# Both halves of every weight slot made by GpSimd, the lower one over the raw slot

**Profiler page.** One profiled execution on the slowest core, in us unless ns is written; L12 is line 12 of the kernel. 1 busy time (PEld: TensorE's weight loads), 2 busy tenths in 40 slices (PEclk: granted clock), 3 DMA queues, 4 the chain that ended last, 5 costly groups with the idle time before them and its releaser, 6 DMA issues. The chain is left out here.

```text
span 2921.6 us, 29179 instructions
## 1 busy us (share of the span) xinstructions
PE 2566.1 (88%) x10346; PEld 1886.6 (65%) x10346; DVE 1233.8 (42%) x1867; ACT 973.2 (33%) x1663; POOL 847.2 (29%) x348
## 2 busy tenths in 40 slices
PE   3788987898988799899999889959999989988997
PEld 3556643676644576577788677737756778867775
DVE  5582266312375333612422774235163053186622
ACT  3342243222573144323122352223432122236222
POOL 2232200332101242034334333413303333443341
PEclk8898776998898899999999999979999989999998
DMA  3122100222100131022123222312202322322230
GB/s 134 51 65 60 56 0 0 65 80 65 51 1 16 57 100 60 29 87 94 58 80 101 72 80 78 96 45 80 87 1 87 87 80 65 101 80 80 80 101 29
DMA packets 51969, 192.49 MB, mean 66 GB/s; under 512 B 6144, under 2 KB 6144, under 8 KB 51200
## 3 DMA queue, kind: packets, MB, share of 16 engines
q1 hardware_dynamic: 50400, 186.43, 20.5%
q10 hardware_dynamic: 1440, 4.30, 0.4%
HBM read 188.61 MB, written 2.10 MB: 65 GB/s over the span
## 5 line engine op out<-in xcount | busy, mean ns | idle before, releaser
L334 POOL TENSOR_TENSOR ring<-raw_ring,ring 128x1024 fp32r<-128x1024 f32 x344 | 847.0, 2470 | 2024.0 <-ACT ring L771 2023.2
L372 PE MATMUL proj<-h,ring 128*128 128x512 f32 (+1 forms) x1600 | 659.7, 412 | 117.8 <-DVE h L1100 89.2
L373 PE MATMUL proj<-h,ring 128*128 128x512 f32 (+1 forms) x1600 | 638.6, 399 | 0.0
L374 PE MATMUL proj<-h,ring 128*128 128x512 f32 (+1 forms) x1600 | 637.6, 398 | 0.0
L771 ACT ACTIVATE ring<-raw_ring 128x1024 fp32r<-128x1024 f32 x344 | 356.7, 1056 | 503.1 <-PE proj L372 442.9
L372 PEld LDWEIGHTS proj<-h,ring 128*128 128x128 f32 x1600 | 312.7, 195 | 213.2 <-issue 60.1
L373 PEld LDWEIGHTS proj<-h,ring 128*128 128x128 f32 x1600 | 314.2, 196 | 68.2 <-issue 6.5
L374 PEld LDWEIGHTS proj<-h,ring 128*128 128x128 f32 x1600 | 313.2, 196 | 66.0
L372 PE MATMUL proj<-y,ring 128*128 128x512 f32 x752 | 300.5, 400 | 40.1 <-ACT state L839 22.3
L373 PE MATMUL proj<-y,ring 128*128 128x512 f32 x752 | 294.7, 392 | 0.0
L374 PE MATMUL proj<-y,ring 128*128 128x512 f32 x752 | 294.6, 392 | 0.0
(11 more groups left out here) (219 smaller groups left out, 3245.5 us busy)
## 6 DMA issues: line engine op xcount, KB each, us to landing
raw_ring<-stream SPq DMA_DIRECT2D x344, 512.0 KB, 3.6
x<-x_in SPq DMA_DIRECT2D x1, 2048.0 KB, 14.1
rows<-rows_in ACTq DMA_DIRECT2D x2, 1024.0 KB, 4.9
out<-x SPq DMA_DIRECT2D x1, 2048.0 KB, 6.3
memraw<-mem_in SPq DMA_DIRECT2D x1, 1024.0 KB, 6.8
rot<-tables_in ACTq DMA_DIRECT2D x2, 512.0 KB, 4.1
const<-const_in SPq DMA_DIRECT2D x1, 513.0 KB, 3.5
ws<-ws_in ACTq DMA_DIRECT2D x2, 256.0 KB, 5.1
```

The costliest lines, as they stand in the source:

```text
L334: nc.gpsimd.tensor_tensor(ring[:, r, 1, :], raw_ring[:, r, :], ring[:, r, 0, :].bitcast(FP32), ALU.subtract).then_inc(split_lower, 1)
L372: first_ = nc.tensor.matmul(o, lhsT[:, 0, :], rhs[:, 0, :], start=start, stop=False)
L373: nc.tensor.matmul(o, lhsT[:, 0, :], rhs[:, 1, :], start=False, stop=False)
L374: return first_, nc.tensor.matmul(o, lhsT[:, 1, :], rhs[:, 0, :], start=False, stop=stop)
```

**Timings so far.**

| | before |
|---|---|
| median of the runs | 2923.58 us |
| span of the profiled execution | 2921.6 us |
| TensorE matmul busy | 2566.1 us (88%) |
| VectorE busy | 1233.8 us (42%) |
| ScalarE busy | 973.2 us (33%) |
| GpSimd busy | 847.2 us (29%), 348 instructions |
| mean DMA rate | 66 GB/s |

**Computes.**

```python
h = rms_norm(x, b_norm[j])
proj = h @ b_w_in[j]
...
x = x + y @ b_w_out[j]
...
merged = (jax.nn.sigmoid(g_a) * (y_a @ w_proj_a[l])
          + jax.nn.sigmoid(g_b) * (y_b @ w_proj_b[l])
          + jax.nn.sigmoid(g_c) * (y_c @ w_proj_c[l]))
x = x + rmsnorm(merged @ w_out[l], post_norm_g[l])
```

**Patch.** GpSimd makes both halves: it waits for the raw slot, copies it with rounding into `upper`, and subtracts into `lower`. `lower` and `raw_ring` are the same memory, so the subtraction writes over the raw slot, and the next transfer into it waits until TensorE has released the slot (`slots_used`) instead of until GpSimd has read it. ScalarE no longer touches weights. GpSimd's loop is unrolled into 344 copies and 344 subtractions. The products are the same, with operands passed as pairs.

```diff
-    raw_ring = sb("raw_ring", [P, RING, SLOT])
-    ring = sb("ring", [P, RING, 2, SLOT], FP32R)
+    upper = sb("upper", [P, RING, SLOT], FP32R)
+    at_lower = cursor[0]
+    lower = sb("lower", [P, RING, SLOT], FP32R)
+    raw_ring = place("raw_ring", at_lower, [P, RING, SLOT])
...
-                sp.wait_ge(split_lower, g * RING + (r + 1 - RING))
+                sp.wait_ge(slots_used, g * RING + (r + 1 - RING))
                 sp.dma_start(raw_ring[:, r, :], src).then_inc(arrived[r], 16)
...
     def pool_program(pool):
-        with pool.Fori(0, SLOTS // RING) as g:
-            for r in range(RING):
-                pool.wait_ge(split_upper, g * RING + (r + 1))
-                nc.gpsimd.tensor_tensor(ring[:, r, 1, :], raw_ring[:, r, :], ring[:, r, 0, :].bitcast(FP32),
-                                        ALU.subtract).then_inc(split_lower, 1)
+        for p in range(SLOTS):
+            r = p % RING
+            pool.wait_ge(arrived[r], 16 * (p // RING + 1))
+            nc.gpsimd.tensor_copy(upper[:, r, :], raw_ring[:, r, :]).then_inc(split_upper, 1)
+            pool.wait_ge(split_upper, p + 1)
+            nc.gpsimd.tensor_tensor(lower[:, r, :], raw_ring[:, r, :], upper[:, r, :].bitcast(FP32),
+                                    ALU.subtract).then_inc(split_lower, 1)
...
-        def upper(p, S, l):
-
-            b_ = 0 if S is first else NF
-            shift = (lambda v, n: v) if S is first else (lambda v, n: l * n + v)
-            act.wait_ge(arrived[p % RING], shift(16 * ((b_ + p) // RING + 1), 16 * NL // RING))
-            if b_ + p >= RING:
-                act.wait_ge(slots_used, shift(b_ + p + 1 - RING, NL))
-            nc.scalar.activation(ring[:, p % RING, 0, :], raw_ring[:, p % RING, :], ACT.Copy)\
-                .then_inc(split_upper, 1)
-
-        def feed(S, l, upto):
-
-            n = NF if S is first else NL
-            for p in range(fed.get(S, 0), min(upto, n)):
-                upper(p, S, l)
-                fed[S] = p + 1
-
         def next_job(S, C):
-            j = C.next("job")
-            feed(S, C.l, S.plan["released", S.section, j] + RING)
-            return j
+            return C.next("job")
```

More of the change, by code:

```diff
@@ L172, in sb @@
         return place(name, at, shape, dt)
-    raw_ring = sb("raw_ring", [P, RING, SLOT])
-    ring = sb("ring", [P, RING, 2, SLOT], FP32R)
+    at_ring = cursor[0]
+    upper = sb("upper", [P, RING, SLOT], FP32R)
+    at_lower = cursor[0]
+    lower = sb("lower", [P, RING, SLOT], FP32R)
+    raw_ring = place("raw_ring", at_lower, [P, RING, SLOT])
     x = sb("x", [P, KT, SEQ])
@@ L347, in slot @@
             def slot(self, name):
-                return ring[:, self.at[name] % RING, :, :]
+                r = self.at[name] % RING
+                return lambda a, b: (upper[:, r, a:b], lower[:, r, a:b])
             def need(self, name):
@@ L370, in products, with both @@
         def products(o, lhsT, rhs, start, stop):
-            first_ = nc.tensor.matmul(o, lhsT[:, 0, :], rhs[:, 0, :], start=start, stop=False)
-            nc.tensor.matmul(o, lhsT[:, 0, :], rhs[:, 1, :], start=False, stop=False)
-            return first_, nc.tensor.matmul(o, lhsT[:, 1, :], rhs[:, 0, :], start=False, stop=stop)
+            first_ = nc.tensor.matmul(o, lhsT[0], rhs[0], start=start, stop=False)
+            nc.tensor.matmul(o, lhsT[0], rhs[1], start=False, stop=False)
+            return first_, nc.tensor.matmul(o, lhsT[1], rhs[0], start=False, stop=stop)
+        def both(src, tile, a, b):
+            return src[:, tile, 0, a:b], src[:, tile, 1, a:b]
         def release(S, W, j, ins):
@@ L401, in full @@
             s = W.slot(name)
-            job(S, C, W, [(name, s[:, :, k * P:k * P + P], src[:, k, :, 0:cols], key(k) if key else None)
+            job(S, C, W, [(name, s(k * P, k * P + P), both(src, k, 0, cols), key(k) if key else None)
                           for k in range(KT)], cols)
@@ L423, in tokens @@
                             pe.wait_ge(*S.after(*key(tile)))
-                        begun, ins = products(o, src[:, tile, :, b * P:b * P + P], s[:, :, k * width:k * width + width],
+                        begun, ins = products(o, both(src, tile, b * P, b * P + P), s(k * width, k * width + width),
                                               n == 0 and k == 0, n == len(slots) - 1 and k == per - 1)
@@ L448, in group @@
                         pe.wait_ge(*S.after(*key(k)))
-                    begun, ins = products(token_bank(j0 + b, b)[:, :], s[:, :, k * P:k * P + P], src[:, k, :, :],
+                    begun, ins = products(token_bank(j0 + b, b)[:, :], s(k * P, k * P + P), both(src, k, 0, SEQ),
                                           k == 0, k == KT - 1)
@@ L660, in up @@
                     s = W.slot(f"up{(n0 + k) // 8}")
-                    pairs.append((f"up{(n0 + k) // 8}", s[:, :, (n0 + k) % 8 * P:(n0 + k) % 8 * P + P],
-                                  y[:, first_in_ + k, :, :], None))
+                    pairs.append((f"up{(n0 + k) // 8}", s((n0 + k) % 8 * P, (n0 + k) % 8 * P + P),
+                                  both(y, first_in_ + k, 0, SEQ), None))
                 job(S, C, W, pairs)
@@ L696, in out_and_merge @@
                         w = W.slot(f"{s}.proj{n // 8}")
-                        pairs.append((f"{s}.proj{n // 8}", w[:, :, n % 8 * P:n % 8 * P + P], y[:, k, :, :],
+                        pairs.append((f"{s}.proj{n // 8}", w(n % 8 * P, n % 8 * P + P), both(y, k, 0, SEQ),
                                       ("y", s, k) if d == 0 else None))
@@ L730, in pe_program @@
                         w = W.slot(f"lg{(at + k) // 8}")
-                        pairs.append((f"lg{(at + k) // 8}", w[:, :, (at + k) % 8 * P:(at + k) % 8 * P + P], y[:, GATE_BLOCKS[n][0], :, :],
+                        pairs.append((f"lg{(at + k) // 8}", w((at + k) % 8 * P, (at + k) % 8 * P + P), both(y, GATE_BLOCKS[n][0], 0, SEQ),
                                       ("xc", GATE_BLOCKS[n][0])))
@@ L754, in act_program @@
     def act_program(act):
-        fed = {}
         loaded = [None]
@@ L905, in act_program @@
         S, C = first, Counts()
-        feed(S, None, RING - 1)
         act.wait_ge(consts_loaded, 16 * N_CONSTS)
@@ L961, in act_program @@
             S, C = layer, Counts(l)
-            fed[S], loaded[0] = 0, None
+            loaded[0] = None
             act.dma_start(lcol[:, :], layer_in[l, :, :]).then_inc(cols_loaded, 16)
             act.dma_start(rot[:, :, :], tables_in).then_inc(cols_loaded, 16)
-            feed(S, l, RING - 1)
             for n in range(QR + KVR):
@@ L1037, in act_program @@
                      bias=lc("b_x", t))
-            feed(S, l, S.plan["released", S.section, C.n["job"]] + RING)
             tables()
```

**Forecast.** TensorE was taken as the bound, busy 88% of the span where the change acts. The terms 23 + 8 + 4 + 5 - 10 = +30 us gave 2954 us; the prediction was 2952 us, range 2918 to 2980 us.

**After the run.** Slower: a run takes 3.3% more time than it did.

The changed kernel takes 3019.98 us (median of 4 runs, 3015.05 to 3021.06) against 2923.39 us for the one before (4 runs, 2922.19 to 2923.84): ratio 1.033, 95% interval 1.0315 to 1.0345, so 96.6 us slower.

The account below looks back on a forecast made before the run.

Parts of the forecast that it names:

- refill of a freed slot: Weight ring: filling a freed slot goes from 3.5 to 7.4 us, 3.8 us more, as the transfer waits for the release.
- The copy: GpSimd, per weight slot: rounding copy taken as 1.3 us, between ScalarE's 1.06 us and GpSimd's two-input 2.47 us.
- The two other ways that it named: Whole kernel: about 2910 us if GpSimd fills earlier without ScalarE's roundings; some 2985 us if copy costs as much as subtraction.
- starts of the four-slot groups: Six groups using four slots interleaved: the fourth is freed only as the group starts; 6 x 3.8 = 23 us lost.
- their ends: Ends of the six four-slot groups: slots are freed only there; perhaps another 8 us lost.
- other slots: Uneven slots of the last branch and short slots of the memory part: 4 us lost.
- VectorE held up: VectorE beside GpSimd's longer busy time: operations slow down, little of it on the path; 5 us lost.
- ScalarE's relief: ScalarE: 1.06 us per slot, 357 us in all, taken off; only about 10 us counted as gained on the path.
- The strongest way to the other side: Weight slots: TensorE waited for ScalarE's late roundings, GpSimd fills earlier; about 2910 us; chance of faster overall 0.17.
- GpSimd's copy might cost as much as the subtraction: GpSimd, per slot: 4.9 us in all, time some 2985 us; no chance of its own, slower overall 0.72.

**Why the kernel got slower, and why the forecast of it was too small.**

The main cause is the overlay. The lower half is written over the raw slot, so a transfer can start only once TensorE has let the slot go, and no raw data waits ready behind the ring. With the raw slots in memory of their own, and GpSimd still making both halves, the kernel took 2947.0 us against 3020.0 us: 73 of the 96.6 us. With the overlay kept and two more slots it took 2956.7 us, 63 us less than the changed kernel. The 24 us that stay with the raw slots apart are a net: GpSimd's copy holds VectorE up, and that costs more than taking the roundings off ScalarE gives back.

Point by point:

- The direction and the mechanism were right: slower, because the refill of a freed slot has the 3.6 us transfer in it, and because four slots used in turn leave no slot ahead. The refill was put at 7.4 us; the trace has 7.75 us from the DMA issue to the end of the subtraction. The copy was put at 1.3 us and took 1.11 us.
- The forecast was 2952 us, at most 2980 us; measured were 3020 us, so a rise of 97 us where 29 were expected. The range missed. (The terms summed to +30 us, 2954 us. The two other ways that it named, 2910 and 2985 us, both lay outside its own range.)
- The refill waits were put at 23 us for the starts of the four-slot groups, 8 us for their ends and 4 us for other slots, 35 us in all. Measured were 19.8, 16.8 and 8.7 us, 45 us in all. The ends were put at half of what they cost: all six lost, up to 3.6 us each, also where other work of TensorE stands between the group and the next slot.
- The step that failed most was left out of the sum: what a wait does to TensorE's clock. After a wait of 4.80 us the granted clock stood at 0.50 (1.2 GHz) until 5 us after the slot was full. Compared matmul by matmul with the kernel before, the pace (the distances between starts where TensorE doesn't wait) cost 33.8 us; with the raw slots apart 6.2 us, with six slots nothing. So some 28 us belong to the refill waits, more than half as much as the waits themselves. (The changed kernel compared directly with the one with raw slots apart gives 23 us; how a matmul beside a wait is counted makes the difference.) The Trainium skill, "TensorE: Matmul & The Clock Gate", section "What's actually happening", has an idle array fall to 1.2 GHz; the trace agrees, 1.00 before and 0.50 after the wait.
- VectorE held up was put at 5 us, and ScalarE's relief at 10 us gained: together 5 us gained. With the raw slots apart, which leaves just these two, the kernel was 24 us slower, so the two together were wrong in sign and by 29 us. The relief is there but smaller than the loss: TensorE's waits for ScalarE's `state` fell from 22.3 to 14.8 us, while those for `gate` and `xpad`, which ScalarE writes once VectorE lets it, rose from 9.9 to 37.7 us, and the first matmul started 4.7 us later. How much each term is alone wasn't measured. The hold-up was mis-sized because it was read from one cast; in the convolution and the gate stage of branch c, VectorE's chain sets when ScalarE may read PSUM and so when TensorE goes on. Making GpSimd's copy twice, with six slots, added 104 us of VectorE time and 44 us to the kernel. The Trainium skill, "SBUF — State Buffer", section "SBUF: two separate sides", has GpSimd and some of VectorE's operations take turns at a shared port pair; these runs agree, an operation of 0.55 us took 2.50 us.
- Sum: 45 + 28 + 24 = 97 us, as measured. The first two terms make 73 us, which is what the run with the raw slots apart took away. The 24 us hold the other 6 us of pace. The close fit owes something to luck, as the waits at VectorE and ScalarE moved both ways between these two kernels and happen to cancel.
- The strongest way to the other side, ScalarE's late roundings being what TensorE waited for, was small: with the raw slots apart the matmuls' waits for slots were 13.4 us, against 16.3 us before. (The 30.6 and 9.4 us that the forecast read for it are the weight loads' and the matmuls' view of nearly the same waits.) That GpSimd's copy might cost as much as the subtraction didn't come true.

How the 24 us divide between the convolution, the gate stage and the start was read from the waits and not tried separately. GpSimd's loop is unrolled in the changed kernel and in every run, so what the unrolling does alone isn't known.

**What to carry to other kernels.**

A staging buffer that is merged with the buffer it feeds saves memory and takes away the prefetch: count the refill again from the release, with the transfer in it, and look for the place where all slots are in use at once. If the memory saved buys more slots, most of the loss comes back (here 63 of 97 us), but at equal memory raw slots of their own were still 10 us faster. Count the start of the kernel too: a fuller ring is filled there beside other work (10.5 us here with six slots). To each wait of TensorE of some microseconds add what the slower clock after it costs. Work moved to GpSimd is not free merely because GpSimd is idle; ask which VectorE chain runs beside it.

**What the runs showed of the hardware.**

- In a wait of TensorE of 4.8 us the granted clock fell from 1.00 to 0.50 (1.2 GHz), and it stayed there for 5 us beyond the wait: 12 matmuls in 5.0 us, against 26 in 6.0 us at 1.00.
- GpSimd's one-input copy of 128x1024 floats took 1.04 us in quiet stretches, less than half of its two-input subtraction (2.39 us) and as long as ScalarE's rounding (1.06 us).
- A VectorE `tensor_scalar` of 0.55 us took 2.50 us, and three `scalar_tensor_tensor` 5.60 us in place of 2.33 us, beside GpSimd. The copies alone held VectorE up too: at the start of the run with two copies a `tensor_scalar` of 0.43 us took 1.30 us while GpSimd only copied.
- An engine that waits for transfers in the middle of its program pays with all that stands behind: ScalarE stood 1199.7 us, and the kernel took 3090 us.
